# The turn of attention's probabilities moved from eight TensorE transposes and a ScalarE copy to one transposing DMA per task

**Trace summary.** The page is one execution under the profiler, slowest core; times in us unless marked ns, Lnnn a source line. Parts: engine busy times, 40 slices in busy tenths (PEclk is TensorE's granted clock), DMA queues, the critical chain, the costliest instruction groups (busy, mean ns, idle before and its releaser), DMA issues.

```text
span 2465.5 us, 33372 instructions; the slowest of 8 cores (2449.8 to 2465.5 us)
## 1 busy us (share of the span) xinstructions
PE 2363.3 (96%) x13297; PEld 1219.3 (49%) x13297; DVE 735.3 (30%) x1287; ACT 423.3 (17%) x962; POOL 142.1 (6%) x267
## 2 busy tenths in 40 slices
PE   6999999999999999989888688999999999999997
PEld 3664566546654665456555234444444444444443
DVE  0112211221112111687576356522211211121128
ACT  0000000000000000355555216100000000000024
POOL 2100000000000000000000000000000000000000
PEclk9999999999999999999999799999999999999999
DMA  9983444434434445136444363574444344434422
GB/s 143 200 166 58 82 69 66 67 67 73 69 52 71 75 69 84 33 120 88 87 91 85 68 142 65 87 116 72 88 69 83 67 82 78 76 71 84 84 75 120
DMA packets 54439, 212.13 MB, mean 86 GB/s; under 512 B 5648, under 2 KB 13200, under 8 KB 46224
## 3 DMA queue, kind: packets, MB, share of 16 engines
q0 software_dynamic: 42480, 165.21, 41.1%
q1 hardware_dynamic: 11808, 44.80, 5.8%
HBM read 360.43 MB, written 14.75 MB: 152 GB/s over the span
## 4 chain that ended last, share of the span: by engine, by line
PE 87%; DMA 5%; DVE 3%; issue 2%; ACT 2%; SPq 0%; POOL 0%; DVEq 0%; ACTq 0%; POOLq 0%
PE ps L203 57%; PE ps L256 25%; PE ps L447 2%; DMA hall_d<-area 2%; DMA r<-hall_d 2%; PE ps L384 2%; DMA xb<-xin 1%; ACT xb L526 1%; ACT area L516 0%; DVE xb L705 0%; SPq L1076 0%; DVE r L736 0%; DVE r L969 0%; DVE r L966 0%; PE ps L315 0%
## 5 line engine op out<-in xcount | busy, mean ns | idle before, releaser
L203 PE MATMUL ps<-xb,wring 128*128 128x384 bf16 (+3 forms) x8240 | 1486.1, 343 | 2.0 <-DMA wring<-wst 2.0
L203 PEld LDWEIGHTS ps<-xb,wring 128*128 128x128 bf16 x8240 | 805.4, 98 | 669.1 <-issue 10.3
L256 PE MATMUL ps<-area 128*128 128x512 bf16 x2904 | 630.2, 379 | 0.0
L744 DVE TENSOR_TENSOR area<-area,ps 128x384 bf16<-128x384 f32 (+1 forms) x220 | 133.7, 608 | 1152.2 <-PE ps L203 1152.2
L256 PEld LDWEIGHTS ps<-area 128*128 128x128 bf16 x2904 | 284.0, 98 | 340.7
L537 ACT ACTIVATE area<-ps 128x384 f32<-128x384 f32 (+1 forms) x220 | 117.4, 534 | 1654.6 <-PE ps L203 1639.7
L736 DVE SCALAR_TENSOR_TENSOR r<-ps,r 128x512 f32<-128x512 f32 x272 | 187.0, 690 | 370.9 <-PE ps L256 362.8
L997 POOL DMA_DIRECT2D wring<-wst x218 | 115.6, 532 | 1667.4 <-PE ps L203 1445.0
L447 PE MATMUL ps<-wring,area 128*128 128x512 bf16 x512 | 115.7, 387 | 12.4 <-DVE r L978 7.0
L447 PEld LDWEIGHTS ps<-wring,area 128*128 128x128 bf16 x512 | 50.3, 99 | 76.7 <-issue 21.1
L384 PE MATMUL ps<-r,area 128*32 128x512 bf16 x448 | 39.5, 515 | 29.5 <-DMA r<-hall_d 29.5
(11 more groups left out here) (103 smaller groups left out, 596.9 us busy)
## 6 DMA issues: line engine op xcount, KB each, us to landing
wring<-wst POOLq DMA_DIRECT2D x218, 512.0 KB, 6.2
area<-wdn POOLq DMA_DIRECT2D x31, 1408.0 KB, 11.8
r<-xrow SPq DMA_DIRECT2D x9, 1024.0 KB, 38.8
r<-hall_d SPq DMA_DIRECT2D x28, 263.0 KB, 5.2
y<-r SPq DMA_DIRECT2D x7, 1024.0 KB, 3.9
area<-vec SPq DMA_DIRECT2D x5, 1024.0 KB, 9.8
xb<-xin POOLq DMA_DIRECT2D x12, 384.0 KB, 25.2
parked<-r SPq DMA_DIRECT2D x4, 1024.0 KB, 4.3
```

Source lines behind the costliest of these rows:

```text
L203: mm = e.matmul(out, m.wring[:, w % NW, k, :], src(k), start=(k == 0), stop=(k == KC - 1))
L256: mm = e.matmul(m.ps[bank][:, :], m.hT[:, c, i * 128:(i + 1) * 128], m.dslot[slot][:, c, :], start=(c == 0), stop=(c == FB - 1))
L744: e.tensor_tensor(m.hT[:, c, t0:t0 + n], m.sil[:, i % 2, 0:n], m.ps[2 * (i % 2) + 1][:, 0:n], ALU.mult).then_inc(m.sem("dve_h%d" % f), 1)
```

**Old kernel.**

| | us |
|---|---|
| time, median of 3 | 2461.52 (2460.93 to 2462.22) |
| the profiled execution: time, and span of its slowest core | 2466.52, 2465.5 |
| PE (TensorE) busy over the span | 2363.3 (96%) |
| DVE (VectorE) busy, ACT (ScalarE) busy | 735.3 (30%), 423.3 (17%) |
| 1220 to 1250 us, in the mixed stage: PE, DVE, ACT busy | 26.17, 20.01, 17.37 of 30 |
| the same stretch: granted TensorE clock, busy share of the 16 DMA engines | 0.90, 0.43 |

**Task.**

```
scores = einsum('bnqhgd,bnkhd->bnhgqk', qb, kb) * ATTN_SCALE     # blocks of 128 queries, 256 keys
scores = where(valid, scores, finfo.min)                          # causal window of 128
probs  = softmax(concatenate([scores, sink], -1), -1)[..., :-1]   # a sink logit per head
out    = einsum('bnhgqk,bnkhd->bnqhgd', probs, vb)
```

**Change tried.** The eight transposes of a task and the copy from PSUM go. ScalarE's queue instead issues one transposing DMA per task, from the exponentials (`e_buf`, 128 queries by 1,024, bf16) to `pT` (128 keys by 8 blocks by 128 queries). It stands right behind the task's exponentials, in iteration `t - 2` of task `t`; the copy stood in iteration `t - 1`. The DMA waits for the exponentials and for the product of task `t - 2`, whose buffer it overwrites. The product of task `t`, and the exponentials of task `t + 2`, wait for the DMA.

```diff
@@ pe_attn
-    t = it + 1
-    if 0 <= t < NB:
-        e.wait_ge(m.sem("act_e"), t + 1)
-        if t >= 1:
-            e.wait_ge(m.sem("act_pT"), t)
-        for p in range(4):
-            for blk in range(2):
-                mm = e.transpose(m.psb[1][:, (p * 2 + blk) * 128:(p * 2 + blk + 1) * 128],
-                                 m.e_buf[:, t % 2, p, blk * 128:(blk + 1) * 128], m.idb[:, 0:128])
-        mm.then_inc(m.sem("pe_pT"), 1)
     t = it
     if 0 <= t < NB:
         i = 1 + t % 8
-        e.wait_ge(m.sem("act_pT"), t + 1)
+        e.wait_ge(m.sem("pT%d" % (t % 2)), 16 * (t // 2 + 1))
@@ act_attn
         e.wait_ge(m.sem("dve_sm"), 4 * (t + 1))
         if t >= 2:
-            e.wait_ge(m.sem("pe_pT"), t - 1)
+            e.wait_ge(m.sem("pT%d" % (t % 2)), 16 * (t // 2))
         for p in range(4):
             e.activation(m.e_buf[:, t % 2, p, :], m.s_buf[:, t % 2, p, :], AF.Exp, bias=sv[:, 4 + p:5 + p],
                          scale=1.0, accum_out=sv[:, 8 + p:9 + p])
         e.activation(sv[:, 16:20], sv[:, 12:16], AF.Exp).then_inc(m.sem("act_e"), 1)
-    t = it + 1
-    if 0 <= t < NB:
-        e.wait_ge(m.sem("pe_pT"), t + 1)
+
+        e.wait_ge(m.sem("act_e"), t + 1)
         if t >= 2:
             e.wait_ge(m.sem("pe_po"), t - 1)
-        e.activation(m.pT[:, t % 2].rearrange("p a b -> p (a b)"), m.psb[1][:, :], AF.Copy).then_inc(m.sem("act_pT"), 1)
+        e.dma_start_transpose(out=m.pT[:, t % 2], in_=m.e_buf[:, t % 2].rearrange("p h k -> p (h k)")
+                              ).then_inc(m.sem("pT%d" % (t % 2)), 16)
```

**Forecast.** In the mixed stage TensorE's stream and, once per channel block, the gated input's trip through DRAM take turns in setting the end. 28 us lost minus 11 gained gives 17 us slower, 2479 us, 8 times in 10 between 2449 and 2580.

**After the run.** The edit cost 0.95% of the run time.

The changed kernel takes 1.0095 times the time before, 95% interval 1.0071 to 1.0119: its runs stand at 2483.57 and 2486.47 us against 2461.7, so some 23 us slower. (Two further runs, in which the cores of one die ran at a granted clock of 0.83 to 0.87, are left out of every comparison; the same holds for the experiments.) The profiled execution is that of 2486.47 us, with 2485.4 us on its slowest core, 19.9 us above the span of before. The mean clock over the span was 0.976 there.

What follows compares the result with a forecast made beforehand.

Steps and rivals of the forecast that it cites:

- The gain: Taking 0.55 us of transposes per task from TensorE in the mixed stage saves 20 x 0.55 = 11 us.
- the share under the trip: Two of a channel block's four tasks stand under the gated input's DRAM trip, where a shorter TensorE stream only waits longer.
- The loss: In each of seven DRAM trips two transposing transfers of about 4 us lengthen the trip by some 4 us: 28 us.
- the transfer's own latency: The transposing DMA's result has nearly two iterations, some 9 to 11 us, before the product needs it, so mostly hidden.

**Why the prediction was right.**

**Direction and mechanism held, and the size nearly.** Forecast were 2479 us, 17 us slower, with a range of 2449 to 2580 and 0.63 for slower; measured are about 2485, 1.0095 times the time before (1.0071 to 1.0119), 23 us slower. The main cause is the one forecast: the transposing transfers run on the 16 DMA engines that also carry the convolution's input on its trip through DRAM (written out once per channel block and read back), and lengthen that trip, on which TensorE already waited. Over seven trips its DMAs took 106.5 us instead of 82.5, and TensorE's wait for them rose from 29.5 to 57.3 us, while its transposes, 0.55 us a task, went. That the transfers do it was shown by leaving them out: with the product fed the unturned exponentials the wait was 33.4 us and the time 0.998 of before. That it is those meeting a trip was shown by splitting them: the 19 of 32 transfers that meet one gave a wait of 55.7 us and 1.0086 (two runs), the 13 others a wait of 35.2 us and 1.0007.

**Not the shift of the work.** The rival was that a shorter TensorE stream moves the trip against other transfers, or only uncovers it. With the transposes put back on TensorE beside the DMA, its stream as long as before, the wait was 43.1 us at the median of the eight cores (54.5 on the slowest) against 24.0 before, and the time stayed at 1.0103. In the changed kernel the median is 52.7: put back, the transposes filled some 10 us of the wait, and cost no time that the runs can tell from nothing (1.0103 against 1.0095).

**The gain was put too high, 11 us, and the share under the trip too low.** The prediction let two of a channel block's four tasks stand under the trip, where a shorter stream only waits longer, and took 20 x 0.55 us as the gain of the rest. In the chain of work that ended last before the change stand 12 of the 32 sets of eight transposes, 6.5 us: five ahead of the first trip, and about one between two trips, behind the convolution, as

```profile
1193.54 0.55 PE ps L315 x8
...
1224.14 0.55 PE ps L315 x8
```

The other three of a block are not on it. Without any turn the kernel gained 0.2%, 5 us (0.1 to 0.3%).

**The loss came out right as a sum, 28 us, and that was luck in its factors.** It was put at two transfers of 4 us per trip, half of which shows: 4 us per trip, 28 in all. By the timeline three transfers meet a trip, not two. One holds each engine for 1.9 us (66 packets of 28 ns), not 4. It was put between 1.5 us (whole rows) and 12.4 (pieces of 256 bytes at the 0.19 us of a packet of some 3.8 KB); the pieces came, but the small packets took 28 ns. Three per trip hold the engines for 5.6 us, of which 106.5 - 78 = 28.5 us over seven trips, 4.1 us each, shows against the kernel without any turn. In time the 32 transfers cost 0.0115, 28 us, give or take 6.

**What makes a transposing DMA dear is only half settled.** A plain copy of the same 256 KB cost 0.006, 15 us, a copy in 256-byte pieces no more than that (1.004 of before each); the transposing one cost 28 us. So about half comes with moving the bytes at all, and half with the turning. Whether that comes by the longer hold on the engines (2.4% of their span against 1.7 and 1.1%) or by the issue on ScalarE's queue (1.25 us against 0.60 and 0.47 us) was not separated. That the hold is what lengthens the trip fits these figures, but is argued and not shown. The Trainium skill says in "Advanced Engine Details and Errata", section X-Bar Transpose (TRN2), that transposing DMAs are as fast as regular ones. Beside this kernel's other traffic they were not: they landed in 5.5 us (median) against 4.3 for the plain copy, and cost nearly twice the time, 28 us against 15.

**Hidden, as forecast, was nearly all of the transfer's own latency.** The product waited 4.8 us in all for the transposing DMA, at 5.5 us to landing and nearly two iterations of slack. The removed copy of 1.0 us per task on ScalarE was replaced by an issue of 1.25 us, so that engine won nothing.

**What to carry to other kernels.**

Before moving work from TensorE to a DMA, look at which wait ends last there: if it is a DMA's, every transfer added in its window can lengthen the path, and the work taken from TensorE only waits longer. Count the transfers that fall into the window, and estimate the price from each one's hold on the engines (packets per engine times the time of one) rather than from its latency. Here three transfers per trip held the engines for 2.5 us as plain copies, 3.9 in pieces and 5.6 transposing, and the trip grew by 1.4, 2.3 and 4.1 us; their landing, 4.3, 4.4 and 5.5 us, would not have told them apart so well. In time the first two were alike, so this is a guide and no law.

The Trainium skill advises in "VectorE: DVE Perf Modes", rules for kernel authors, to transpose 128x128 on TensorE where PSUM will do as the destination, and through the DMA otherwise. Here the turned blocks were copied out of PSUM before their use, 1.0 us per task on ScalarE that nothing waited for. Even with that copy TensorE was the cheaper place, as the 1.0095 shows, so taken by the letter the second half of the advice did not hold for this kernel.

**What the runs showed of the hardware.**

- The issue of one transposing DMA of 256 KB held ScalarE's queue for 1.25 us in the changed kernel (1.83 at most); that of a plain copy of the same bytes 0.47 us.
- A 256-byte packet took 28 ns of an engine on average in the transposing DMA of the changed kernel. This is no fixed price: by the same working it was 0.008 x 16 x 2460.5 / 13728 = 23 ns with only the 13 transfers outside the trips, and 0.032 x 16 x 2489.1 / 33792 = 38 ns with the transposes put back beside the DMA. In the plain DMA of the same pieces it took 0.017 x 16 x 2474.3 / 33280 = 20 ns, in the copy by rows a packet of 2 KB 0.011 x 16 x 2462.5 / 4608 = 94 ns: eight small plain ones cost less than double one large one.
- In the fourth trip of the changed kernel a transposing DMA was issued while SyncE's queue issued the four reads of the way back, and those four took 3.24 us together, against 1.72 to 1.97 before the change. That the one delayed the other is not shown.
